# Attention: probabilities turned by a product with a diagonal tile instead of scaled and transposed

### What is the reference?

```
s = einsum('bqhd,bkhd->bhqk', q, k) * scale      # + bias, causal mask
p = softmax(s)                                   # rows: queries
o = gate * einsum('bhqk,bkhd->bqhd', p, v)       # gate only in the first mixer's branches
```

### Which lines change?

The scaled tile `pn` is gone. A tile `dg` of 128 x 128, the identity times the coefficient of each row, is made for each unit, and each block of `pr` is turned and scaled at once by a matmul with `pr` as the stationary operand and `dg` as the moving one. Without `beside` (`ev_nsa`, `ev_mla`), GpSimd makes `dg`, with the gate as a second factor, so VectorE's multiplication by the gate goes, and ScalarE makes all the copies to `pT`, VectorE none. With `beside` (`s_fox`), ScalarE makes `dg` in place of the scaled tile and the copies stay divided as they were. `pr` has 2R-1 buffers instead of R, and the exponential waits for a unit's turning and not for its scaling.

```diff
--- before.py
+++ after.py
@@ -382,8 +382,9 @@
     pairs = len(jobs) // 2
     with ExitStack() as mem, stage(
             nc, name, "scored biased maxed exped inv coef scaled turned placed valued stored " + (beside.sems if beside else "")) as (block, s):
-        pr = mem.enter_context(nc.sbuf_tensor(name + "_p", [P, R, SEQ], F32))
-        pn = mem.enter_context(nc.sbuf_tensor(name + "_pn", [P, R, SEQ], F32))
+        HELD = 2 * R - 1
+        pr = mem.enter_context(nc.sbuf_tensor(name + "_p", [P, HELD, SEQ], F32))
+        dg = mem.enter_context(nc.sbuf_tensor(name + "_dg", [P, R, P], F32))
         pT = mem.enter_context(nc.sbuf_tensor(name + "_pT", [P, 4, NT, SEQ], F32))
         st = mem.enter_context(nc.sbuf_tensor(name + "_st", [P, 4, 8], F32))
         PS = C.PS
@@ -400,6 +401,19 @@
             @block.gpsimd
             def _(pool):
                 beside.pool(pool, s)
+        else:
+            @block.gpsimd
+            def _(pool):
+                for u in range(U):
+                    job, i = jobs[u // NT], u % NT
+                    pool.wait_ge(s["coef"], u + 1)
+                    if u >= R:
+                        pool.wait_ge(s["turned"], u - R + 1)
+                    to, inv = dg[:, u % R], st[:, 2, u % 8:u % 8 + 1]
+                    if job["gate"] is None:
+                        nc.gpsimd.tensor_scalar(to, C.ident[:, :], inv, None, ALU.mult).then_inc(s["scaled"], 1)
+                    else:
+                        nc.gpsimd.tensor_scalar(to, C.ident[:, :], inv, job["gate"](i), ALU.mult, ALU.mult).then_inc(s["scaled"], 1)
 
         @block.tensor
         def _(pe):
@@ -421,8 +435,8 @@
                 if u >= 2:
                     pe.wait_ge(s["placed"], u - 1)
                 for kb in range(i + 1):
-                    ins = nc.tensor.transpose(PS[:, 3 + u % 2, kb * P:(kb + 1) * P], pn[:, u % R, kb * P:(kb + 1) * P],
-                                              C.ident[:, :])
+                    ins = nc.tensor.matmul(PS[:, 3 + u % 2, kb * P:(kb + 1) * P], pr[:, u % HELD, kb * P:(kb + 1) * P],
+                                           dg[:, u % R, :], start=True, stop=True)
                 ins.then_inc(s["turned"], 1)
 
             def values(m, kb):
@@ -461,9 +475,11 @@
             def exps(u):
                 i = u % NT
                 act.wait_ge(s["maxed"], u + 1)
-                if u >= R:
-                    act.wait_ge(s["scaled"], u - R + 1)
-                nc.scalar.activation(pr[:, u % R, 0:(i + 1) * P], PS[:, banks[u % R], 0:(i + 1) * P], ACT.Exp,
+                if u >= 8:
+                    act.wait_ge(s["scaled"], u - 7)
+                if u >= HELD:
+                    act.wait_ge(s["turned"], u - HELD + 1)
+                nc.scalar.activation(pr[:, u % HELD, 0:(i + 1) * P], PS[:, banks[u % R], 0:(i + 1) * P], ACT.Exp,
                                      bias=st[:, 0, u % 8:u % 8 + 1], accum_out=st[:, 1, u % 8:u % 8 + 1]).then_inc(s["exped"], 1)
 
             def scale(u):
@@ -471,12 +487,12 @@
                 act.wait_ge(s["coef"], u + 1)
                 if u >= R:
                     act.wait_ge(s["turned"], u - R + 1)
-                nc.scalar.activation(pn[:, u % R, 0:(i + 1) * P], pr[:, u % R, 0:(i + 1) * P], ACT.Copy,
+                nc.scalar.activation(dg[:, u % R], C.ident[:, :], ACT.Copy,
                                      scale=st[:, 2, u % 8:u % 8 + 1]).then_inc(s["scaled"], 1)
 
             def place(u):
 
-                if u % 4 not in (1, 2):
+                if beside and u % 4 not in (1, 2):
                     return
                 j, i = u // NT, u % NT
                 act.wait_ge(s["turned"], u + 1)
@@ -490,7 +506,7 @@
             for u in range(U + LAG + 1):
                 if u < U:
                     exps(u)
-                if 0 <= u - 1 < U:
+                if beside and 0 <= u - 1 < U:
                     scale(u - 1)
                 if 0 <= u - LAG < U:
                     place(u - LAG)
@@ -520,7 +536,7 @@
                 job, i = jobs[u // NT], u % NT
                 dve.wait_ge(s["exped"], u + 1)
                 at = slice(u % 8, u % 8 + 1)
-                if job["gate"] is None:
+                if job["gate"] is None or not beside:
                     nc.vector.reciprocal(st[:, 2, at], st[:, 1, at]).then_inc(s["coef"], 1)
                 else:
                     nc.vector.reciprocal(st[:, 3, at], st[:, 1, at]).then_inc(s["inv"], 1)
@@ -528,7 +544,7 @@
                     nc.vector.tensor_tensor(st[:, 2, at], st[:, 3, at], job["gate"](i), ALU.mult).then_inc(s["coef"], 1)
 
             def place(u):
-                if u % 4 in (1, 2):
+                if not beside or u % 4 in (1, 2):
                     return
                 j, i = u // NT, u % NT
                 dve.wait_ge(s["turned"], u + 1)
```

### What does the profiler show before the change?

The page is one execution under the profiler, slowest core; times in us unless marked ns, Lnnn a source line. Parts: engine busy times, 40 slices in busy tenths (PEclk is TensorE's granted clock), DMA queues, the critical chain, the costliest instruction groups (busy, mean ns, idle before and its releaser), DMA issues. The chain is left out here.

```text
span 2251.7 us, 32885 instructions
## 1 busy us (share of the span) xinstructions
PE 2099.2 (93%) x12425; PEld 1621.3 (72%) x12425; DVE 1275.6 (57%) x1807; ACT 987.9 (44%) x1298; POOL 184.4 (8%) x183
## 2 busy tenths in 40 slices
PE   7997878999999999998999999998999789998998
PEld 5863334778888878887887888786577359777776
DVE  3367756443233244434666666888368655436888
ACT  2136737332123221121666665774253653415774
POOL 0010000000000000001311000002112120002111
PEclk9999999999999999999999999999999899998999
DMA  8008011243234135012887877995320000227996
GB/s 248 22 20 300 1 24 40 72 127 90 85 98 127 38 100 177 1 38 99 282 282 277 282 271 278 370 392 219 118 75 28 12 1 1 77 73 232 394 369 260
DMA packets 221136, 337.61 MB, mean 150 GB/s; under 512 B 50325, under 2 KB 135477, under 8 KB 221022
## 3 DMA queue, kind: packets, MB, share of 16 engines
q1 hardware_dynamic: 213886, 315.74, 41.3%
q0 software_dynamic: 7136, 20.34, 2.5%
HBM read 308.02 MB, written 26.95 MB: 149 GB/s over the span
## 5 line engine op out<-in xcount | busy, mean ns | idle before, releaser
L1573 DVE TENSOR_TENSOR moe_pass_wL<-moe_pass_w,moe_pass_wH 128x2048 fp32r<-128x2048 f32 (+1 forms) x144 | 303.3, 2112 | 111.1 <-ACT moe_pass_wH L1494 111.1
L1494 ACT ACTIVATE moe_pass_wH<-moe_pass_w 128x2048 fp32r<-128x2048 f32 (+1 forms) x144 | 254.8, 1773 | 129.5 <-PE PS L579 88.7
L577 PE MATMUL PS<-moe_pass_wL,moe_pass_xgH 128*128 128x512 f32 (+1 forms) x384 | 147.3, 384 | 6.6 <-DVE moe_pass_wL L1573 4.1
L1573 DVE TENSOR_TENSOR hm_pass_wL<-hm_pass_w,hm_pass_wH 128x2048 fp32r<-128x2048 f32 x60 | 135.7, 2287 | 27.0 <-ACT hm_pass_wH L1494 27.0
L579 PE MATMUL PS<-moe_pass_wH,moe_pass_xgH 128*128 128x512 f32 (+1 forms) x384 | 142.7, 372 | 0.0
L578 PE MATMUL PS<-moe_pass_wH,moe_pass_xgL 128*128 128x512 f32 (+1 forms) x384 | 142.7, 371 | 0.0
L577 PE MATMUL PS<-xnT_low,ffn_upH 128*128 128x512 f32 x352 | 139.3, 396 | 0.3 <-PE PS L579 0.3
L579 PE MATMUL PS<-ffn_xH,ffn_upH 128*128 128x512 f32 x352 | 139.0, 395 | 0.0
L578 PE MATMUL PS<-ffn_xH,ffn_up_low 128*128 128x512 f32 x352 | 137.5, 391 | 0.0
L73 PE MATMUL PS<-ones,ident 128*128 128x128 f32 x830 | 105.8, 287 | 13.6 <-PEq L42 13.6
L1494 ACT ACTIVATE hm_pass_wH<-hm_pass_w 128x2048 fp32r<-128x2048 f32 x60 | 111.9, 1911 | 12.3 <-PEq L1381 6.1
(11 more groups left out here) (868 smaller groups left out, 4878.5 us busy)
## 6 DMA issues: line engine op xcount, KB each, us to landing
moe_pass_w<-in_moe_w_down SPq DMA_DIRECT2D x40, 1024.0 KB, 6.7
moe_pass_w<-in_moe_w_gate SPq DMA_DIRECT2D x32, 1024.0 KB, 7.2
moe_pass_w<-in_moe_w_up SPq DMA_DIRECT2D x32, 1024.0 KB, 8.0
hm_pass_w<-in_exp_w_gate SPq DMA_DIRECT2D x40, 512.0 KB, 7.4
hm_pass_w<-in_exp_w_up SPq DMA_DIRECT2D x40, 512.0 KB, 7.5
hm_pass_w<-in_exp_w_down SPq DMA_DIRECT2D x40, 512.0 KB, 6.8
od_W<-in_od_w_in SPq DMA_DIRECT2D x12, 1024.0 KB, 11.6
moe_pass_w<-in_moe_w_gate SPq DMA_DIRECT2D x16, 768.0 KB, 7.0
```

Source lines behind the costliest of these rows:

```text
L577: nc.tensor.matmul(out, lh, rl, start=start, stop=False)
L1494: nc.scalar.activation(wH[:, i % S, 0:n], w[:, i % R, 0:n], ACT.Copy).then_inc(s["high"], 1)
L1573: nc.vector.tensor_tensor(wL[:, i % S, 0:n], w[:, i % R, 0:n], f32(wH[:, i % S, 0:n]), ALU.subtract) \
```

### How fast was the old version?

| what | value |
|---|---|
| median of three runs | 2251.68 us (2245.21 to 2252.06) |
| the profiled execution | 2253.22 us, span 2251.7 us |
| TensorE (PE) busy | 2099.2 us, 93% |
| VectorE (DVE) busy | 1275.6 us, 57% |
| ScalarE (ACT) busy | 987.9 us, 44% |
| GpSimd (POOL) busy | 184.4 us, 8% |

### What was predicted before the run?

TensorE was taken to bound the attentions, needing 107 us in ev_nsa and 50.5 in ev_mla plus remaining waits. Stage changes of +1, +3 and +2 us sum to +6, less 1 for prologues: 2257 us, range 2245 to 2269.

### What happened to the run time?

The edit hardly moved the run time (+0.4%).

The changed kernel takes 2262.15 us (median of 12 runs, 2253.99 to 2269.4) against 2252.66 us before (median of 12: eleven of 2245.21 to 2254.74, and one of 2654.75): 1.004 times, 95% interval 1.003 to 1.005, so 9.5 us slower. The profiled execution took 2261.49 us.

The account below looks back on a forecast made before the run.

Parts of the forecast that it names:

- Slower, 2257 us in 2245 to 2269: Whole kernel: 2257 us predicted, with chances of 0.42 for slower, 0.38 for the same and 0.2 for faster.
- +1, +3 and +2: Predicted growth in us of ev_nsa, ev_mla and s_fox, in that order; the sum is +6 us.
- less 1 for shorter prologues: Whole kernel: prologues that get shorter were to give back 1 us of the +6 us.
- A transpose is one record and a plain f32 matmul two: Turning on TensorE: 0.115 us more a block, 18 us in ev_nsa (160 blocks), 9 us in ev_mla (80).
- the waits before the turning mostly go: TensorE's 17.8 us wait in ev_nsa for copies to pT, and 23.0 us on weight loads for ScalarE's scaling, should mostly go.
- ScalarE's account: ev_nsa: scaling taken off ScalarE saves 35 us (64 x 551 ns); copies taken over from VectorE give back about half.
- No wait for GpSimd: Diagonal tile: GpSimd has three units of time to make it, so no wait for it was expected.
- 4 and 2.5 us of waits left: TensorE's waits left in ev_nsa and ev_mla, on top of 107 and 50.5 us of its own work.
- +2 us in `s_fox`, from 10 us more work for TensorE: s_fox: TensorE rises to 68 of 77 us at the lower clock; other work sets much of the order.
- ScalarE's saving there, forecast at 5 us: s_fox: ScalarE saves some 0.16 us a unit; gaining its 5 us belonged to the strongest faster case, 2243 us.

### Why was the prediction right in direction and range, and which term was mis-sized?

The main cause: the change handed the copy to `pT` of each job's fourth unit, 512 columns wide, from VectorE to ScalarE, behind an exponential in ScalarE's list, and TensorE needs just these copies soon after it has turned (transposed) the unit's probabilities. In `ev_nsa` the first value products of the pairs of jobs waited 9.1 us for them, where they had waited 3.6 us for VectorE's. With these copies ahead of the exponential and nothing else altered, `ev_nsa` fell from 118.6 to 109.2 us and `ev_mla` from 58.8 to 54.1, and the kernel took 2249.73 us (0.9963 of the kernel before, 2255.24 us in the same series) instead of 2262.15 (1.004 of 2252.66).

- **Slower, 2257 us in 2245 to 2269.** Measured 2262.15 us: the sign and the range were right. Of +9.5 us, the profiles place 4.7 in `ev_nsa`, 4.2 in `ev_mla` and 0.3 in `s_fox`; the forecast had +1, +3 and +2, less 1 for shorter prologues, which no run shows by itself. Part of that is luck. The forecast got its loss from TensorE's added work; with the copies in a better order, TensorE has the same work and the kernel is faster than before. And two misses in `ev_nsa` partly cancel: the forecast's 18 us on the 92.5 of the whole stage make 110.9 us of TensorE work, where 105.1 were measured, and its 4 us of waits became 13.5.
- **A transpose is one record and a plain f32 matmul two, so TensorE gets 18 us more to do in `ev_nsa` and 9 in `ev_mla`.** About right where it was tried alone, too much for the changed kernel. With the two-record turning as the only change to the kernel before, TensorE's busy time rose by 17.8 us (92.5 to 110.3) and 7.5 us (45.9 to 53.4), and only 4.1 and 1.7 us of that lengthened the stages; the rest fell into waits. In the changed kernel, against the same kernel with one-record transposes, it is 13.6 us more (91.5 to 105.1) and 5.5 (46.8 to 52.3). The same 599 records of `ev_nsa` are busy for 105.1 to 110.3 us in the kernels with two records, so busy time is not work alone. The mean duration of a record hides the price: the median of either kind is about 0.27 us (273 and 275 ns), and only the spacing of a run of them (0.107 us against two at 0.111) tells them apart. The Trainium skill, page "TensorE: Matmul & The Clock Gate", section "Part 4: PE-mode transpose", gives about 275 ns for a 128 x 128 bf16 transpose in one kernel, of which it puts the greater part down to a modelled access latency; the 273 ns of the f32 transposes here are close to it.
- **With the scaling off ScalarE, the waits before the turning mostly go.** They went, from 17.8 us to 4.3 in `ev_nsa`, but not for that reason alone. With two-record matmuls as the only change, and the scaling still on ScalarE, 5.2 us were left; with the scaling off ScalarE and one-record transposes, the copies on ScalarE, 12.2 us. The diagonal tile in place of the scaled one, with two records on both sides and the copies divided on both, is worth 118.0 - 111.5 = 6.5 us in `ev_nsa` and 1.6 in `ev_mla`; the deeper buffers of `pr` and the gate's move off VectorE came with it and were not separated. ScalarE's account held: 78.0 to 59.4 us busy, so about half of its 35 us was given back.
- **No wait for GpSimd.** Not quite: weight loads waited 6.2 us for the diagonal tile in `ev_nsa`, 13 times, 3.4 us of it in the first units, though no wait of a matmul there ended on GpSimd. They waited 5.0 us in the kernel with the copies divided, which is faster than before all the same.
- **The step that failed: 4 and 2.5 us of waits left, since both engines end well below TensorE.** TensorE idles for 13.5 us in `ev_nsa` and 6.5 in `ev_mla`. Busy shares do not say when a result comes: ScalarE had time enough for the copies, 59 of 119 us, and its list had some of them in the wrong place. The first value product of a pair of jobs follows the pair's last turning by only one 128-column score and one 128-column turning, so the 512-column copy of that last unit has no slack: 9.1 of the 13.5 us. Another 3.6 us are turnings that wait for the first job's 512-column copy. The forecast priced the move of the copies by ScalarE's load and did not ask what stands ahead of them. With the 512-column copies alone back on VectorE the stages took 111.6 and 55.0 us; with the 128-column copies back instead, 118.5 and 58.7. With all copies divided as before, TensorE's 4.9 idle us in `ev_nsa` came close to the 4 that the forecast allowed.
- **+2 us in `s_fox`, from 10 us more work for TensorE.** It grew by 0.3 us in the profiles, and TensorE's busy time there by 3.1 us only (69.1 to 72.2), at a granted clock of 0.92 instead of 0.83; ScalarE's saving there, forecast at 5 us, held (55.0 to 50.0). What raised the clock was not tested, and the 0.3 us is no measure of the change: the changed code of this stage took 85.4 to 89.2 us in six profiles, against 88.9 in the one of the kernel before.

So the loss of `ev_nsa` is a sum of three parts, each with a run at either end: +4.1 us for the second record, -6.5 for the diagonal tile, +7.1 for the copies in ScalarE's order; for `ev_mla` +1.7, -1.6 and +4.1. The sizes hold for this order of steps: taken out of the changed kernel instead, the second record is worth 6.2 and 2.8 us. Each length is that of one profile; kernels that differ only in the 128-column copies agree within 0.3 us in these two stages. What is left open: the spread of `s_fox`, and of the unchanged stages, so small differences between whole times are not explained to the microsecond here.

### What carries over to other kernels?

When work moves to an engine with time to spare, look up what stands ahead of it in that engine's list and which consumer has the least slack; 16 copies of 0.6 us, each behind one exponential, cost 9.4 us of a 119 us stage. A transpose that becomes a plain f32 product doubles its records on TensorE, which can be worth it if it takes a pass off the engine that TensorE waits for, but only if the waits really go. Before a mixed change is dropped, undo its parts one at a time: here the same change with these copies reordered is a gain of 0.4% (0.2 to 0.6).

### What did the runs show of the hardware that was not expected?

GpSimd made the diagonal tile faster with two factors than with one: 452 ns with the coefficient and the gate in `ev_nsa`, 604 ns with the coefficient alone in `ev_mla`, for the same 128 x 128 tile. Rows of the tile views after (durations ns min/median/max):

```profile
L416 POOL TENSOR_SCALAR ev_nsa_dg<-ident,ev_nsa_st,ev_gate x64: 447/452/453, 170.8 to 280.8; 128x128 f32<-128x128 f32 x64
```

```profile
L414 POOL TENSOR_SCALAR ev_mla_dg<-ident,ev_mla_st x32: 600/604/608, 340.0 to 389.9; 128x128 f32<-128x128 f32 x32
```

`s_fox` ran at a higher mean granted clock with plain matmuls in the turning (0.92 to 0.94 in the kernels with two records) than with transposes (0.83, the kernel before); full speed is 2.4 GHz and the lower level 1.2. In the changed code its length was 85.4 to 86.5 us in four profiles, at 0.94, and 88.9 and 89.2 in two, at 0.92; no run here shows what sets which.
